# Running the sample group's HGRN state update between its attention heads, and a packed weight set for the warm-up's up-projection

**Profiler page.** One profiled execution on the slowest core, in us unless ns is written; L12 is line 12 of the kernel. 1 busy time (PEld: TensorE's weight loads), 2 busy tenths in 40 slices (PEclk: granted clock), 3 DMA queues, 4 the chain that ended last, 5 costly groups with the idle time before them and its releaser, 6 DMA issues.

```text
span 2533.0 us, 31256 instructions; the slowest of 8 cores (2507.0 to 2533.0 us)
## 1 busy us (share of the span) xinstructions
PE 1762.1 (70%) x9428; PEld 831.7 (33%) x9428; DVE 1120.0 (44%) x2248; ACT 1094.0 (43%) x2001; POOL 141.7 (6%) x266
## 2 busy tenths in 40 slices
PE   3772047988798578869967886996788695257145
PEld 1342012243343223434422343442234342235133
DVE  3452014245653534566353456635345664113454
ACT  4651027644433665434366543436644340440023
POOL 1100110000001000000000000000000000000001
PEclk8865568859899876789987678997767898655568
DMA  9959992103268210124521023442102243752866
GB/s 186 222 101 219 199 234 100 34 1 108 106 163 222 91 59 18 69 108 157 166 93 57 18 68 106 157 152 93 45 17 92 100 150 125 214 144 41 198 202 247
DMA packets 68230, 309.38 MB, mean 122 GB/s; under 512 B 7554, under 2 KB 29442, under 8 KB 36114
## 3 DMA queue, kind: packets, MB, share of 16 engines
q0 software_dynamic: 42704, 264.32, 37.0%
q1 hardware_dynamic: 25362, 43.05, 5.8%
HBM read 302.28 MB, written 59.40 MB: 143 GB/s over the span
## 4 chain that ended last, share of the span: by engine, by line
PE 46%; DMA 17%; ACT 15%; DVE 14%; issue 7%; DVEq 1%; ACTq 0%; POOL 0%; POOLq 0%; SPq 0%
PE pb L364 22%; DMA sb_wbuf<-W 7%; PE pb L1108 5%; PE pb L659 3%; DMA sb_wbuf<-Wb 3%; DMA Wb<-sb_wbuf 3%; PE pb L663 3%; PE pb L372 2%; PE pb L844 2%; ACT L489 2%; DMA hs<-ss_s0f 2%; DVE sb_stat L346 2%; ACT L564 2%; PE pb L841 2%; ACT L568 2%
## 5 line engine op out<-in xcount | busy, mean ns | idle before, releaser
L364 PE MATMUL pb<-sp_xTb,sb_wbuf 128*128 128x512 bf16 (+1 forms) x2080 | 464.7, 390 | 165.8 <-ACT sp_qh L564 82.8
L364 PE MATMUL pb<-sp_bufC,sb_wbuf 128*128 128x512 bf16 (+1 forms) x1584 | 320.5, 363 | 97.5 <-DMA sb_wbuf<-W 91.5
L364 PEld LDWEIGHTS pb<-sp_xTb,sb_wbuf 128*128 128x128 bf16 x2080 | 208.0, 106 | 420.0 <-issue 237.3
L364 PEld LDWEIGHTS pb<-sp_bufC,sb_wbuf 128*128 128x128 bf16 x1584 | 145.6, 100 | 271.6 <-issue 111.9
L93 POOL DMA_DIRECT2D sb_wbuf<-Wb x169 | 90.3, 534 | 1810.0 <-PE pb L364 1196.8
L1108 PE MATMUL pb<-sb_wbuf,sp_bufA 128*128 128x512 bf16 x704 | 156.2, 384 | 10.0 <-DMA sb_wbuf<-W 10.0
L687 ACT ACTIVATE sp_eT<-pb 128x256 bf16<-128x256 f32 (+1 forms) x408 | 139.2, 372 | 19.0
L564 ACT ACT_TABLE_LOAD x48 | 61.6, 1283 | 168.2 <-PE pb L364 167.4
L674 DVE TENSOR_TENSOR sp_oaT<-pb,sp_rec 64x256 bf16<-64x256 f32 x136 | 57.4, 422 | 163.7 <-ACT sp_rec L669 150.8
L372 PE MATMUL pb<-sb_wbuf,sp_xTb 128*128 128x512 bf16 x480 | 122.8, 407 | 6.5 <-ACT sp_qh L564 6.5
L690 DVE TENSOR_TENSOR sp_eT<-sp_eT,sb_masks 128x512 bf16<-128x512 bf16 (+1 forms) x140 | 59.4, 425 | 138.7 <-ACT sp_eT L687 138.7
(11 more groups left out here) (235 smaller groups left out, 2760.8 us busy)
## 6 DMA issues: line engine op xcount, KB each, us to landing
sb_wbuf<-Wb POOLq DMA_DIRECT2D x169, 1024.0 KB, 5.3
sb_wbuf<-W POOLq DMA_DIRECT2D x35, 1024.0 KB, 16.6
Wb<-sb_wbuf POOLq DMA_DIRECT2D x35, 1024.0 KB, 12.2
sp_xtok<-xtok SPq DMA_DIRECT2D x17, 512.0 KB, 4.7
y<-sp_yout SPq DMA_DIRECT2D x16, 512.0 KB, 2.6
ss_s0f<-s SPq DMA_DIRECT2D x8, 1024.0 KB, 7.0
hs<-ss_s0f SPq DMA_DIRECT2D x8, 1024.0 KB, 10.5
sp_xTb<-xT POOLq DMA_DIRECT2D x5, 1024.0 KB, 15.0
```

The lines of the kernel that those rows point to most:

```text
L364: T.op("pe", lambda e: e.matmul(pb[bank][:, 0:N], lhsT=wbuf[wslot][:, k, ci4 * 128:(ci4 + 1) * 128], rhs=rhs_of_k(k), start=(k == 0), stop ...
```

**Starting point.**

- median of 3 runs: 2531.27 us (2528.53 to 2537.1)
- the profiled execution: 2534.07 us; span of its slowest core, core 2: 2533.0 us
- spans of the 8 cores: 2507.0 to 2533.0 us, mean granted clock 0.771 to 0.779
- TensorE matmul busy: 1762.1 us (70%)
- VectorE busy: 1120.0 us (44%)
- ScalarE busy: 1094.0 us (43%)
- DMA packets: 309.38 MB, mean 122 GB/s
- chain of waits: PE 46%, DMA 17%, ACT 15%, DVE 14%, issue 7%

**Task.**

```python
D_MODEL = 1024; SEQ = 16384; DEC_BATCH = 128; DEC_SEQ = 8
N_HEADS = 16; HEAD_DIM = 64; N_KV_HEADS = 4; WINDOW = 128; D_FF = 2816

def hgrn_sample(q, k, v, log_f, s0):
    def step(S, inp):
        q_t, k_t, v_t, lf_t = inp
        S = jnp.exp(lf_t)[..., None] * S + k_t[..., None] * v_t[..., None, :]
        return S, jnp.einsum('bhd,bhdv->bhv', q_t, S)
    ...
def conv_ffn(x, conv_buf, w_up_l, conv_w_l, conv_b_l, w_down_l):
    T = x.shape[1]
    u, val = jnp.split(x @ w_up_l, 2, axis=-1)
    u_ext = jnp.concatenate([conv_buf.astype(u.dtype), u], axis=1)
    c = conv_b_l + sum(conv_w_l[j] * u_ext[:, j:j + T] for j in range(CONV_W))
    h = jax.nn.gelu(c) * val
    return h @ w_down_l, u_ext[:, -(CONV_W - 1):]

def trunk_layer(x, attn_fn, hgrn_fn, conv_buf, ...):
    qa, ka, va, hq, hf, hi, hg, ga, gb = split_columns(x @ w_in_l)
    o_attn, attn_state = attn_fn(...)
    q, k, v, log_f = hgrn_gates(hq, hf, hi, lb)
    o_hg, hg_state = hgrn_fn(q, k, v, log_f)
    o_hg = rms_norm(o_hg..., norm_g_l).astype(x.dtype) * jax.nn.silu(hg)
    merged = jax.nn.sigmoid(ga) * o_attn + jax.nn.sigmoid(gb) * o_hg
    x = layer_norm(DEEPNORM_ALPHA * x + merged @ w_out_l, ln1_g_l, ln1_b_l)
    ffn_out, conv_state = conv_ffn(x, conv_buf, w_up_l, conv_w_l, conv_b_l, w_down_l)
    return layer_norm(DEEPNORM_ALPHA * x + ffn_out, ln2_g_l, ln2_b_l), ...
```

**Change tried.** Two things are changed. Six more weight units are added to the input in float32; they hold the 22 chunks of the `u` half of the up-projection alone. The warm-up takes these six instead of the eleven mixed ones, and they are not stored back. The eleven mixed units are then wanted for the first time in the first full stage, so their float32 reads and bf16 stores move there. In the sample stage, the state update is put into functions, with the same instructions, and two of its eight groups are emitted after each of the four attention heads; its opening part comes before the first head, and its closing part after the last. Two PSUM banks stay reserved through the attention.

```diff
-NU_W = 35
+NU_W = 41
...
+U_..., U_UPW0 = ..., 35
...
+    for m in range(NFF):
+        W[U_UPW0 + m // 4, :, :, 128 * (m % 4):128 * (m % 4) + 128] = kp(wu[:, 128 * m:128 * m + 128])
...
             if st == 0:
-                units += list(range(U_UP0, U_UP0 + 11))
+                units += list(range(U_UPW0, U_UPW0 + 6))
...
                     T.dma("pool", f"w{s}", wbuf[s][:].rearrange("p k c -> p (k c)"), W_d[u], writes=[("w", s)])
-                    converted.add(u)
-                    pending_store[i] = u
+                    if u < U_UPW0:
+                        converted.add(u)
+                        pending_store[i] = u
...
+                        HS = {}
+                        def hs_pre():
...
+                        def hs_group(g):
+                            sl = g % 2
+                            for bl in range(GS):
+                                b = GS * g + bl
+                                for h in range(8):
+                                    T.op("pe", lambda e: e.matmul(pb[HS['binter'][h // 4]][:, ...],
+                                                                  lhsT=s0b[sl][:, bl, h, :], rhs=q_dT[:, h, b * 8:(b + 1) * 8], ...
+                                km = rot("kem", 2)
+                                T.op("dve", lambda e: e.tensor_scalar(out=kem[km][:], in0=ke[:, 0, :, :], scalar1=rowmask[:, b:b + 1], ...
+                                for hh in range(2):
+                                    bc = nb()
+                                    for h4 in range(4):
+                                        T.op("pe", lambda e: e.matmul(pb[bc][...], lhsT=kem[km][:, h, :], rhs=hv[:, 0, ...], ...
+                                    for h4 in range(4):
+                                        T.op("dve", lambda e: e.scalar_tensor_tensor(out=s0f[sl][:, bl, h, :], ...
+                            T.dma("sp", f"hs{sl}", hs_d[...], s0f[sl][:], reads=[("s0f", sl)])
+                            if g + 2 < NG:
+                                s0_load(g + 2)
+                        def hs_post(bintra, binter):
...
+                        HS['bintra'], HS['binter'] = hs_pre()
                         for k in range(4):
...
                             pend["sattn"] = (k, [g_new, cached], [g_new, cached], slice(0, 128))
+                            for g in range(k * NG // 4, (k + 1) * NG // 4):
+                                hs_group(g)
                         attn_finish(*pend.pop("sattn"))
+                        hs_post(HS['bintra'], HS['binter'])
...
-                    for ci in range(44):
+                    for ci in range(24 if warm else 44):
                         if ci % 4 == 0:
-                            wslot = ws_next(U_UP0 + ci // 4)
-                        kind, m = UP_CHUNKS[ci]
-                        if warm and kind == "val":
+                            wslot = ws_next((U_UPW0 if warm else U_UP0) + ci // 4)
+                        if warm and ci >= NFF:
                             continue
+                        kind, m = ("u", ci) if warm else UP_CHUNKS[ci]
```

More of the change, by code:

```diff
@@ L133 @@
             [("val", NFF - 2), ("val", NFF - 1)]
-U_F0, U_KV, U_HI0, U_HI1, U_O0, U_O1, U_UP0, U_DN0 = 0, 13, 14, 15, 16, 17, 18, 29
+U_F0, U_KV, U_HI0, U_HI1, U_O0, U_O1, U_UP0, U_DN0, U_UPW0 = 0, 13, 14, 15, 16, 17, 18, 29, 35
 def build_weight_units(w_in, w_out, w_up, w_down):
@@ L302, in build_program @@
         ws_state = {"issued": 0, "pos": 0}
-        Wb_d = nc.dram_tensor("Wb16", [NU_W, 128, 4096], BF16, kind="Internal").ap()
+        Wb_d = nc.dram_tensor("Wb16", [U_UPW0, 128, 4096], BF16, kind="Internal").ap()
         converted = set()
@@ L748, in phase @@
                     else:
+                        T.fence(X1_KEYS, OH_KEYS)
+                        HS = {}
+                        def hs_pre():
+                            bintra = []
+                            for hh in range(2):
+                                bA = nb()
+                                for h4 in range(4):
+                                    h = hh * 4 + h4
+                                    T.op("pe", lambda e: e.matmul(pb[bA][:, h4 * 128:(h4 + 1) * 128], lhsT=k_dT[:, h, :], rhs=q_dT[:, h, :],
+                                                                  start=True, stop=True),
+                                         reads=[("k_dT", h), ("q_dT", h)], writes=[("pb", bA)], inc=(h4 == 3))
+                                as_ = rot("ats", 2)
+                                T.op("dve", lambda e: e.tensor_tensor(out=ATs[as_][:, :].rearrange("p (h t) -> p h t", t=128),
+                                                                      in0=pb[bA][:, :].rearrange("p (h t) -> p h t", t=128),
+                                                                      in1=masks[:, 6, :].unsqueeze(1).broadcast_to([128, 4, 128]), op=ALU.mult),
+                                     reads=[("pb", bA), "masks"], writes=[("ATs", as_)])
+                                bo = nb()
+                                for h4 in range(4):
+                                    h = hh * 4 + h4
+                                    T.op("pe", lambda e: e.matmul(pb[bo][:, h4 * 128:(h4 + 1) * 128], lhsT=hv[:, 0, h * 128:(h + 1) * 128],
+                                                                  rhs=ATs[as_][:, h4 * 128:(h4 + 1) * 128], start=True, stop=True),
+                                         reads=[("hv", 0), ("ATs", as_)], writes=[("pb", bo)], inc=(h4 == 3))
+                                fs = rot("f", 2)
+                                T.op("act", lambda e: e.activation(out=ftmp[fs][:], in_=pb[bo][:, :], func=AF.Copy),
+                                     reads=[("pb", bo)], writes=[("ftmp", fs)])
+                                bintra.append(fs)
+                            binter = [nb(), nb()]
+                            reserved.update(binter)
+                            return bintra, binter
@@ new lines, in hs_group @@
+                        def hs_group(g):
[3 more added lines that the diff above has]
+                                for h in range(8):
+                                    T.op("pe", lambda e: e.matmul(pb[HS['binter'][h // 4]][:, (h % 4) * 128 + b * 8:(h % 4) * 128 + (b + 1) * 8],
+                                                                  lhsT=s0b[sl][:, bl, h, :], rhs=q_dT[:, h, b * 8:(b + 1) * 8],
+                                                                  start=True, stop=True),
+                                         reads=[("s0b", sl), ("q_dT", h)], writes=[("pb", HS['binter'][h // 4])],
+                                         inc=(h == 7))
+                                km = rot("kem", 2)
+                                T.op("dve", lambda e: e.tensor_scalar(out=kem[km][:], in0=ke[:, 0, :, :], scalar1=rowmask[:, b:b + 1], scalar2=None,
+                                                                      op0=ALU.mult),
+                                     reads=KE_KEYS + ["rowmask"], writes=[("kem", km)])
+                                for hh in range(2):
+                                    bc = nb()
+                                    for h4 in range(4):
+                                        h = hh * 4 + h4
+                                        T.op("pe", lambda e: e.matmul(pb[bc][:, h4 * 128:(h4 + 1) * 128], lhsT=kem[km][:, h, :],
+                                                                      rhs=hv[:, 0, h * 128:(h + 1) * 128], start=True, stop=True),
+                                             reads=[("kem", km), ("hv", 0)], writes=[("pb", bc)], inc=(h4 == 3))
+                                    for h4 in range(4):
+                                        h = hh * 4 + h4
+                                        T.op("dve", lambda e: e.scalar_tensor_tensor(out=s0f[sl][:, bl, h, :], in0=s0f[sl][:, bl, h, :],
+                                                                                     scalar=dec[:, h, b:b + 1],
+                                                                                     in1=pb[bc][:, h4 * 128:(h4 + 1) * 128], op0=ALU.mult, op1=ALU.add),
+                                             reads=[("s0f", sl), ("dec", h), ("pb", bc)], writes=[("s0f", sl)])
+                            T.dma("sp", f"hs{sl}", hs_d[GS * g:GS * g + GS].rearrange("b h k v -> k b h v"), s0f[sl][:], reads=[("s0f", sl)])
+                            if g + 2 < NG:
+                                s0_load(g + 2)
@@ new lines, in hs_post @@
+                        def hs_post(bintra, binter):
+                            for hh in range(2):
+                                T.op("dve", lambda e: e.tensor_tensor(out=ohT[:, hh * 4:hh * 4 + 4, :],
+                                                                      in0=pb[binter[hh]][:, :].rearrange("p (h t) -> p h t", t=128),
```

(5 more changed lines are left out.)

**Estimate beforehand.** It took transfers to bound the warm-up, late conversions to delay the first full stage, and state transfers mostly to idle VectorE in the sample stage: -70 + 28 - 40 = -82 us from 2531, so 2449 us, range 2418 to 2484.

**Effect.** The edit saved 2.2% of the run time.

The changed kernel takes 2478.99 us against 2533.84 us before (medians of 10 runs each). The ratio is 0.9782, with a 95% interval of 0.9768 to 0.9795. A few runs of either kernel, in which one die was slower at a lower clock, lie up to 5% above the others, and the ratio leaves them out. The spans in the profiled execution are 2447.1 to 2473.5 us; the slowest core is now core 5, where it was core 2.

The account below looks back on a forecast made before the run.

Parts of the forecast that it names:

- The warm-up, forecast -70 us: Warm-up, bound by transfers: five visits go (51 us), six stores go (24 us), less a few us for the refill.
- Five of eleven visits: Warm-up: five weight-unit visits dropped at 10.2 us each, 51 us gained.
- The six stores: Warm-up: the six visits left lose their stores, estimated at 3 to 5 us each, 24 us gained.
- The few us taken off for the refill: Warm-up: a few us subtracted from the gain because the refill after the six units stays.
- The debt of the first full stage, forecast +28 us: First full stage: 17 conversions at 10.2 us each end near 811 us, where it ended near 792; 28 us charged.
- waits at the start of the chunks: First full stage: waits included in the 28 us charge, without a size of their own.
- The forecast's way to a slower kernel: First full stage's 528 matmuls run slow, adding some 95 us; sample stage gives nothing: 2556 us; chance of slower 0.03.
- its two durations: First full stage: slow matmul pace of 631 ns, shown by the longest ones, against 379 ns.
- The sample stage, forecast -40 us: Sample stage: interleaving runs state stores and reloads under the next head's attention, gaining 40 of 50.9 us.
- the 50.9 us of VectorE's idle time: Sample stage's state update: VectorE idle for 50.9 us beside 44.4 us of work, mostly for state transfers.

**Why the prediction was right in direction and range, and 30 us too low.**

The forecast was 2449 us in a range of 2418 to 2484, and the changed kernel took 2479 us. The main cause of the gain is the packed weight set of the warm-up: alone it brought the kernel from 2532 to 2493 us (ratio 0.983), and the reordering of the sample stage alone brought a ratio of 0.9934. The result lies only 5 us inside the slow end of the range, since one of the three terms was three times too large.

**The warm-up, forecast -70 us, measured -67 us.** The reading was that one weight unit costs 10.2 us there, since loads and stores keep the transfers busy all the time while TensorE waits. The trace has that: a DMA share of 1.01, which is full use, with TensorE busy for 6.93 of 100 us. Five of eleven visits went, which I put at 51 us. With the packed units stored back, the first full stage began 16 us later than in the changed kernel and 51 us earlier than in the kernel before, and these 51 us belong to the five visits: 10.2 us each, as read. The six stores had been put at 3 to 5 us each, 24 us in all, and were worth 2.7 each, 16 us. The few us taken off for the refill (5 in the sum) had no row behind them, and they hid part of that error.

**The debt of the first full stage, forecast +28 us, measured +26 us.** The moved conversions made 17 there instead of 6. The forecast put 16 x 10.2 = 163 us between the freeing of the buffers and the end of the last one; on core 5 of the changed kernel the second load starts at 582.0 us and the last one lands at 747.9 us, 166 us later. That working gave 19 us of debt; the other 9 us of the 28 were charged for waits at the start of the chunks, with no row for them. In the trace the fourth load starts only at 606.1 us, 22 us after the third, when the up-projection has used its first unit, so there is such a wait, and that the 9 us were about right is partly luck. After the change its transfers are busy for 94% of the two projections instead of 65%, and these take 155 us instead of 129 (means of the cores). What made this sum right was to find when the buffers come free, and to ask which of TensorE's work and the 17 conversions ends later. The forecast's way to a slower kernel, in which the waiting TensorE falls to its slow pace for the whole stage, did not happen: the granted clock there fell from 0.95 to 0.90 only, and the median matmul took 379 ns as before. The 95 us charged for it are also not what its two durations give, since 528 x (631 - 379) ns is 133 us.

**The sample stage, forecast -40 us, measured -13 us.** This is the term that was mis-sized, and it holds 27 of the 30 us. The step that failed was: "Interleaved, a state's store and reload run under the next head's attention. TensorE and VectorE still wait for each other within a group, so I take 40 of the 50.9 us." That the transfers run under the attention was right; the 40 us were not. Three things were wrong in them.

1. The 50.9 us of VectorE's idle time were counted as if they were all there to be had. Only 29.5 us of them ended with a state load. The rest is the hand-over within the update (8.6 us ended with TensorE's products, 2.8 us with VectorE itself, and 10 us are short gaps without a named cause), and the new order keeps it: after the change 27.9 us of idle time remain in front of the same instructions (core 5), none of them ended by a state load.
2. They were read on the slowest core, core 2. There attention and update took 167 us, and the change brought 23 us; in the mean of the cores they took 157 us, and it brought 13. On core 0 (2236 to 2430 us) only 12.9 us of the idle time ended with a state load:

```profile
L919 DVE SCALAR_TENSOR_TENSOR ss_s0f<-ss_s0f,sb_dec,pb 128x128 f32<-128x128 f32 x128 | 44.4, 347 | 36.5 <-DMA ss_s0f<-s 12.9 <-PE pb L914 9.5 <-DVE ss_s0f L919 2.8
```

3. To take 40 us, where 29.5 ended with a load, counts on an overlap of TensorE and VectorE that no row showed, and the instruction order allows next to none. Two groups behind each head are four sequences in a row. TensorE has only 5.7 us of work in 16 us of such a run and stands still while VectorE works it off; then VectorE has 1.7 us of work in the 14 us of the next head. With the state transfers left out, the old order took 144.2 us for attention and update, and the new order with them took 143.9. With the transfers left out, the new order took 143.7. So the new order removed the transfer waits, all but a few tenths of a microsecond of them, and nothing else. With the same instructions in slices of one sequence, placed between parts of the attention, the stretch fell to 113.7 us and the kernel to 2448 us. That is 43 us less than the 157 us before, so the 40 us of the forecast were there to be had, by another mechanism and another order of the instructions than the forecast ones.

The Trainium skill, "Perfetto Trace Analysis", section "Optimization Strategy", says that a kernel whose most contended engine changes over time may gain if these stretches are interleaved. This case agrees with a condition: four sequences behind a head brought no overlap (143.9 against 144.2 us), and one sequence at a time brought 30 us.

Why the cores of one execution differ by some microseconds (153 to 167 us for attention and update before the change, 144 us on all of them after it), and which core ends last, is left open.

**What to carry to other kernels.**

Idle time in front of an instruction is not a gain until it is parted by what ended it, and read on more than the slowest core; what an interleaving can bring is the busy time of one engine that falls into the other's waits, and here it came with slices of one sequence and not with slices of four; sizes between them were not tried. Add the busy times of the two engines in a stretch: if the sum is the stretch's length, they probably take turns, shorter windows inside it can confirm that, and a finer order of the same instructions is worth a try. Work moved from a stage bound by transfers into one bound by TensorE comes back as far as the transfers there run out of slack (here 26 of 67 us), and most of that could be foreseen from the pace per unit and the time at which the buffers come free.

**What the runs showed of the hardware.**

- A bf16 store of 1 MB in the warm-up, beside float32 loads that already keep the transfers busy (DMA share 1.01 without the stores, core 2, 252 to 284 us), cost 2.7 us, where its issue-to-landing time is a median of 11.2 us (core 1, 250 to 300 us, with the packed units stored); a load and store together cost 10.2 us. The Trainium skill, "DMA: Bandwidth & Descriptors", section "Issuing engines are not separate DMA queues", says that the transfers that ScalarE, SyncE and GpSimd start run on the same 16 DMA engines and interleave with each other; here GpSimd started all of these. That the store's cost is so far below its landing time fits this.
- The granted clock stayed at 0.50 to 0.51, the 1.2 GHz level, through attention and update in every order tried, even where TensorE was busy for 80.05 of 115 us with matmuls of 8 to 256 columns.
